# A routed expert block: 32 more tokens by gathered rows, and running sums of time steps through DRAM

**Profiler page.** The page is one execution under the profiler, slowest core; times in us unless marked ns, Lnnn a source line. Parts: engine busy times, 40 slices in busy tenths (PEclk is TensorE's granted clock), DMA queues, the critical chain, the costliest instruction groups (busy, mean ns, idle before and its releaser), DMA issues. The chain is left out here.

```text
span 4914.0 us, 64203 instructions
## 1 busy us (share of the span) xinstructions
PE 4809.2 (98%) x23874; PEld 4158.7 (85%) x23874; DVE 3171.1 (65%) x4182; ACT 1577.4 (32%) x1535; POOL 1308.7 (27%) x549
## 2 busy tenths in 40 slices
PE   8999998999999999999999999999999899999998
PEld 6787777888888877887879999999999788888887
DVE  5666655887888611101158866667774699888888
ACT  3222233333333322212233257832222222222221
POOL 2333331000000043443434452256662011111110
PEclk9999999999999999999999999999999999999999
DMA  3222222222222244334233367899996799888885
GB/s 124 84 81 85 81 105 89 98 88 96 81 93 89 92 150 152 126 126 170 102 122 114 112 226 280 280 322 338 341 336 244 292 340 320 298 301 307 309 298 199
DMA packets 252797, 920.40 MB, mean 187 GB/s; under 512 B 38065, under 2 KB 112433, under 8 KB 175153
## 3 DMA queue, kind: packets, MB, share of 16 engines
q1 hardware_dynamic: 197424, 650.93, 37.8%
q0 software_dynamic: 55296, 268.53, 15.4%
HBM read 840.93 MB, written 78.45 MB: 187 GB/s over the span
## 5 line engine op out<-in xcount | busy, mean ns | idle before, releaser
L201 POOL TENSOR_TENSOR ring_low<-ring_raw,ring_high 128x2048 fp32r<-128x2048 f32 x161 | 748.8, 4651 | 2138.2 <-ACT ring_high L196 2138.2
L219 PE MATMUL rt_acc<-h_high,ring_high 128*128 128x384 f32 (+1 forms) x2304 | 790.6, 343 | 6.2 <-POOL ring_low L201 3.2
L220 PE MATMUL rt_acc<-h_low,ring_high 128*128 128x384 f32 (+1 forms) x2304 | 785.0, 341 | 0.0
L221 PE MATMUL rt_acc<-h_high,ring_low 128*128 128x384 f32 (+1 forms) x2304 | 784.9, 341 | 0.0
L196 ACT ACTIVATE ring_high<-ring_raw 128x2048 fp32r<-128x2048 f32 x336 | 643.6, 1916 | 395.7 <-PE mix_s_acc L221 126.8
L219 PEld LDWEIGHTS rt_acc<-h_high,ring_high 128*128 128x128 f32 x2304 | 433.3, 188 | 19.0 <-DVE h_low L239 5.1
L219 PE MATMUL hg_acc<-h_high,ring_high 128*128 128x512 f32 x1088 | 434.7, 400 | 12.4 <-DVEq L1144 12.4
L221 PEld LDWEIGHTS rt_acc<-h_high,ring_low 128*128 128x128 f32 x2304 | 433.0, 188 | 10.3
L220 PEld LDWEIGHTS rt_acc<-h_low,ring_high 128*128 128x128 f32 x2304 | 433.2, 188 | 9.4
L221 PE MATMUL hg_acc<-h_high,ring_low 128*128 128x512 f32 x1088 | 426.5, 392 | 0.0
L220 PE MATMUL hg_acc<-h_low,ring_high 128*128 128x512 f32 x1088 | 425.1, 391 | 0.0
(11 more groups left out here) (336 smaller groups left out, 9623.3 us busy)
## 6 DMA issues: line engine op xcount, KB each, us to landing
ring_raw<-u_tiles SPq DMA_DIRECT2D x128, 1024.0 KB, 5.0
ring_raw<-v_tiles SPq DMA_DIRECT2D x128, 1024.0 KB, 6.3
ring_raw<-w_hg SPq DMA_DIRECT2D x64, 1024.0 KB, 5.1
ring_raw<-w_ssd SPq DMA_DIRECT2D x48, 1024.0 KB, 4.8
ring_raw<-w_mix_s SPq DMA_DIRECT2D x32, 1024.0 KB, 5.0
ring_raw<-w_mix_h SPq DMA_DIRECT2D x32, 1024.0 KB, 4.8
gelu<-sb_rt_gelu SPq DMA_DIRECT2D x128, 192.0 KB, 4.9
weights_gelu<-gelu SPq DMA_DIRECT2D x32, 768.0 KB, 8.1
```

The source lines that it names most:

```text
L201: nc.gpsimd.tensor_tensor(ring.low[:, slot], ring.raw[:, slot], ring.high[:, slot].bitcast(F32), ALU.subtract).then_inc(ring.low_ready, 1)
L219: nc.tensor.matmul(out, high[:, m], x_high[:, k, tokens], start=(k == 0), stop=False, skip_group_check=True)
L220: nc.tensor.matmul(out, high[:, m], x_low[:, k, tokens], start=False, stop=False, skip_group_check=True)
L221: last = nc.tensor.matmul(out, low[:, m], x_high[:, k, tokens], start=False, stop=(k == KT - 1), skip_group_check=True)
```

**Timings so far.**

| what | value |
|---|---|
| median of 3 runs (lowest to highest) | 4916.67 us (4914.51 to 4918.97) |
| the profiled execution: time, span | 4915.81 us, 4914.0 us |
| busy: TensorE, VectorE, ScalarE, GpSimd | 4809.2 us (98%), 3171.1, 1577.4, 1308.7 us |
| VectorE: one dot of 128 gathered rows (L2104) | 2286 ns, x128 |
| GpSimd: one gather of rows of u (L1632), one indirect add (L1833), one low part (L201) | 1567, 1862, 4651 ns |
| U tile load of 1024 KB, issue to landing | 5.0 us |
| gaps of TensorE at U stage matmuls (L219 in rt_acc, all forms) | 6.2 us in all |

**Computes.**

```python
# SSD: a_cum is the running sum of a*dt inside each chunk of 128 tokens
y_off = einsum('bclgn,bcgrpn,bgrcl->bclgrp', cc, states, exp(a_cum))

# expert layer: 8 heads, 2 x 128 sub-keys, 16 of 16384 experts for each token and head
q = (h @ w_q).reshape(t, 8, 2, 128)
s = einsum('thpd,hpkd->thpk', q, sub_keys)
s1, i1 = top_k(s[:, :, 0], 16);  s2, i2 = top_k(s[:, :, 1], 16)
top_s, pos = top_k(all pairs s1 + s2, 16)
idx = i1 * 128 + i2 at pos;      gate = softmax(top_s)
act = gelu(einsum('td,tkd->tk', h, u[idx]))      # u is 16384 x 2048
out = einsum('tk,tkd->td', gate * act, v[idx])   # v is 16384 x 2048
```

**Change tried.** Of the 384 columns of a U tile, the last 32 tokens are taken out, so a tile has 352. Their 128 (head, k) slots are packed: partition 32r + i holds token i of the 32 and slot r of four, so that one gather of 128 rows serves four slots, 32 gathers in all. Small matmuls (`pick`) move row numbers, gates and places into this packing, and h of these tokens is turned to rows and copied to four partition blocks. The packed dots, and the first 16 of tokens 0 to 127, 48 in all, are fetched and dotted while the heads are routed, six a head; a head now comes with four U tiles instead of two. The gate table phase takes three dots a pair instead of two, and the tiles behind it 1.2 a tile instead of 1.5. The packed gates are multiplied with their GELU before they are added in DRAM, and the output stage reads 1.0 as the GELU of those tokens. In the SSD stage the running sums are made once by four matmuls, stored, and loaded back broadcast for each step; the two matmuls a step that made them are gone.

```diff
+PACK = 32
+COPIES = P // PACK
+DENSE = REST - PACK
+HEAD_COLS = TOPK // COPIES
+PACK_COLS = HK // COPIES
+HEAD_UNITS = 6
+HEAD_KEYS = HEAD_UNITS - 2
+OWN_FIRST = 2
+BATCH = HEAD_COLS + OWN_FIRST
 VGROUP = 4
...
-        sp.dma_start(self.gelu, scratch["gelu"][ds(VGROUP * g, VGROUP)].rearrange("a p t -> p a t")
+        sp.dma_start(self.gelu[:, :, 0:DENSE], scratch["gelu"][ds(VGROUP * g, VGROUP)].rearrange("a p t -> p a t")
...
+            def load_sums(p, c):
+                if c > 1 or type(p) is not int or p > 0:
+                    sp.wait_ge(decayed, NC * p + c)
+                sp.dma_start(sums[:, c % 2], sums_dram[ds(HPG * p, HPG), c * CH:(c + 1) * CH].unsqueeze(0)
+                             .to_broadcast([P, HPG, CH])).then_inc(sums_landed[c % 2], 16)
...
+                if s == 0:
+                    sp.wait_ge(sums_kept, 1)
+                    sp.dma_start(sums_dram, y_sq[0:SSD_HEADS, 1]).then_inc(sums_stored, 16)
+                if s == 2:
+                    sp.wait_ge(sums_stored, 16)
+                if s >= 2:
+                    load_sums(0, s - 2)
...
+                        c = s - 2
+                        act.wait_ge(sums_landed[c % 2], 32 * p + (16 * (c // 2) + 16))
+                        nc.scalar.activation(decay0[:], sums[:, c % 2], ACT.Exp).then_inc(decayed, 1)
 
...
+            def sum_steps():
+                pe.wait_ge(adt_ready, 1)
+                for c in range(NC):
+                    last = nc.tensor.matmul(ps_turn[0:SSD_HEADS, c * CH:(c + 1) * CH], adt[:, c], const["upto"],
+                                            start=True, stop=True)
+                last.then_inc(adt_summed, 1)
...
-                for o, lhs in ((ps_decay, later), (ps_decay0, ones)):
-                    nc.tensor.matmul(o[:], lhs[:], high, start=True, stop=False)
-                    nc.tensor.matmul(o[:], lhs[:], low, start=False, stop=True)
+                nc.tensor.matmul(ps_decay[:], later[:], high, start=True, stop=False)
+                nc.tensor.matmul(ps_decay[:], later[:], low, start=False, stop=True)
...
+            def keep_sums():
+                dve.wait_ge(adt_summed, 1)
+                v.tensor_copy(y_sq[0:SSD_HEADS, 1], ps_turn[0:SSD_HEADS]).then_inc(sums_kept, 1)
                 chain.after(v.tensor_tensor(adt[:], adt[:], adt_high[:].bitcast(F32), ALU.subtract))
...
+            load_of(0, 3)
+            sp.wait_ge(pack_taken, 1)
+            for r in range(1, COPIES):
+                sp.dma_start(h_pack[r * PACK:(r + 1) * PACK], h_pack[0:PACK]).then_inc(pack_copied, 16)
+            with sp.Fori(0, HEADS - 1) as i:
+                load_of(i, 4)
+                load_of(i, 5)
+                store_of(i, 2)
...
-                gather(pool, rows, dram["u_rows"], row_of, k, k % SLOTS).then_inc(gathered[k % SLOTS], 16)
+                q = k + (EARLY_DOTS - EARLY_OWN)
+                pool.wait_ge(dotted, q + 1)
...
+            def fetch_early(q):
+                batch, i = q // BATCH, q % BATCH
+                pool.wait_ge(dotted, q + 1)
+                if i < HEAD_COLS:
+                    pool.wait_ge(pack_kept, batch + 1)
+                    k = HEAD_COLS * batch + i
+                    ins = gather(pool, rows, dram["u_rows"], pack_at, k, q % SLOTS)
+                else:
+                    pool.wait_ge(own_first, 1)
+                    ins = gather(pool, rows, dram["u_rows"], row_of, OWN_FIRST * batch + (i - HEAD_COLS), q % SLOTS)
+                ins.then_inc(gathered[q % SLOTS], 16)
+
...
+            def add_pack(e):
+                head = e // HEAD_COLS
+                if e == 0:
+                    pool.wait_ge(pack_ready, 1)
...
+                pool.indirect_dma_start(added_flat,
+                                        bass.IndirectOffsetOnAxis(ap=pack_added_at[:, e:e + 1], axis=0),
+                                        pack_gate[:, e:e + 1], None, compute_op=ALU.add).then_inc(pack_added[head], 16)
...
+            for n in range(1, FIRST + 2 * FREE_PAIRS + 1):
+                split_low(nc, pool, ring, n % 2, n)
+                batch = (n - 5) // HEAD_UNITS - 1
+                last_batch = batch >= HEADS - 1
+                if (n - 5) % HEAD_UNITS < 3 and 0 <= batch < HEADS - 1 or n in (FIRST + 3, FIRST + 4, FIRST + 5):
+                    for _ in range(BATCH // 3):
+                        fetch_early(early)
+                        early += 1
+            assert early == EARLY_DOTS
             pool.wait_ge(own_ready, 1)
...
+            for f in range(LATE_OWN):
+                fetch(EARLY_OWN + f)
+                if f == 0:
                     pool.wait_ge(added_ready, 1)
-                add_gates(k)
+                for _ in range(2 if f >= LATE_OWN - (HK - LATE_OWN) else 1):
+                    add_gates(regular)
+                    regular += 1
...
+            def turn_pack():
+                pe.wait_ge(h_taken, 1)
+                for k in range(KT):
+                    o = ps_gate[k // 4][0:PACK, k % 4 * P:(k % 4 + 1) * P]
+                    nc.tensor.matmul(o, h[0][:, k, T - PACK:T], ident[:], start=True, stop=False)
+                    last = nc.tensor.matmul(o, h[1][:, k, T - PACK:T], ident[:], start=False, stop=True)
+                last.then_inc(pack_turned, 1)
...
+            def pick(into, src):
+                for r in range(COPIES):
+                    last = nc.tensor.matmul(into(slice(r * PACK, (r + 1) * PACK)), const["ident"][:, P - PACK:P],
+                                            src(slice(r * HEAD_COLS, (r + 1) * HEAD_COLS)), start=True, stop=True,
+                                            skip_group_check=True)
+                return last
+
+            def pick_rows(head):
+                pe.wait_ge(row_ready, head + 1)
+                pick(lambda p: ps_gate[3][p, 0:HEAD_COLS], lambda k: pack_row[:, k]).then_inc(picked, 1)
+
+            def project(n, s, tokens=slice(OWN, T - PACK)):
                 pe.wait_ge(ring.low_ready, ring.base + n + 1)
                 pe.wait_ge(acc_read, n + 1)
                 product(nc, acc[s][:, 0:tokens.stop - tokens.start], ring.high[:, s], ring.low[:, s], h[0], h[1],
                         tokens=tokens).then_inc(ring.used, 1)
 
...
             with pe.Fori(1, HEADS) as i:
-                project(4 * i, 0, slice(0, T))
-                project(4 * i + 1, 1, slice(0, T))
+                project(HEAD_UNITS * i, 0, slice(0, T))
+                project(HEAD_UNITS * i + 1, 1, slice(0, T))
                 match(i, 0)
-                project(4 * i + 2, 0)
+                project(HEAD_UNITS * i + 2, 0)
                 match(i, 1)
-                project(4 * i + 3, 1)
+                project(HEAD_UNITS * i + 3, 1)
+                pick_rows(i - 1)
+                project(HEAD_UNITS * i + 4, 0)
+                project(HEAD_UNITS * i + 5, 1)
...
             ins.then_inc(h_taken, 1)
+            for done in tok_stored:
+                dve.wait_ge(done, 16 * (KT // TOK))
+            dve.wait_ge(pack_turned, 1)
+            for a in range(KT // 4):
+                ins = vec.tensor_copy(h_pack[0:PACK, a * 4 * P:(a + 1) * 4 * P], ps_gate[a][0:PACK])
...
+            def early_dots(n):
+                dve.wait_ge(pack_copied, 16 * (COPIES - 1))
+                for q in range(dots_made[0], dots_made[0] + n):
+                    slot, batch, i = q % SLOTS, q // BATCH, q % BATCH
+                    dve.wait_ge(gathered[slot], 16 * (q // SLOTS) + 16)
+                    with_h, into, k = ((h_pack, pack_dot, HEAD_COLS * batch + i) if i < HEAD_COLS else
+                                       (h_tok[:], dots, OWN_FIRST * batch + (i - HEAD_COLS)))
+                    vec.tensor_tensor_reduce(rows[:, slot], rows[:, slot], with_h, 1.0, 0.0, ALU.mult, ALU.add,
+                                             into[:, k:k + 1]).then_inc(dotted, 1)
...
+            def keep_rows(head):
+                cols = slice(HEAD_COLS * head, HEAD_COLS * (head + 1))
+                dve.wait_ge(picked, head + 1)
+                chain.after(vec.tensor_copy(pack_place[:, cols], ps_gate[3][:, 0:HEAD_COLS]))
+                vec.tensor_copy(pack_at[:, cols], pack_place[:, cols]).then_inc(pack_kept, 1)
...
+                    if s == 0 and head > 1:
+                        early_dots(BATCH - 2)
+                    if s == 1 and head > 0:
+                        keep_rows(head - 1)
...
+                row_numbers(head)
+                if head > 0:
+                    early_dots(2)
...
+            with dve.Fori(0, GATE_PAIRS // 4) as i:
+                for q in range(4):
+                    n = 8 * i + (FIRST + 2 * FREE_PAIRS + 2 * q)
+                    hot_rows(4 * i + q, 0)
+                    hot_rows(4 * i + q, 1)
                     low(n + 1, 1)
-                    take_dot(4 * i + 2 * q, 2 * q, i)
-                    hot_rows(2 * i + q, 2)
-                    hot_rows(2 * i + q, 3)
```

(45 more changed lines are left out.)

157 lines of the change are left out of this document (105 added, 52 removed).

**After the run.** The kernel needs nearly the same time, 0.19% less.

With the change the kernel took 4905.06 us (median of 19 runs, 4897.71 to 4919.11), before it 4916.47 us (19 runs, 4913.27 to 4919.18). The ratio is 0.9981, 95% interval 0.9974 to 0.9987. The forecast of 4842 us, range 4825 to 4868, missed by 63 us.

A forecast was written before the change was run, and what follows sets the result against it. TensorE was taken to bound the kernel wherever the change acts. Its savings of 95 us, less 9 us of added work and 11 us allowed for waits, gave -75 us: 4842 us, range 4825 to 4868.

The forecast's parts named there:

- The price of a column: U stage, 6144 matmuls: 32 fewer columns save 0.0132 us each, -81 us.
- a weight load: Matmuls: a fixed floor from it is not near, 0.106 us each at 128 columns against 0.158 asked by 352.
- The SSD part: SSD stage: 64 matmuls of 512 columns go at 0.2247 us each, -14 us; the sums add 1 us.
- The sum without stalls: TensorE time over the kernel: -95 us saved and +9 us added, before 11 us allowed for waits.
- added TensorE work: New TensorE matmuls: 3.4 us for turning, 5 us for picks, 1 us for the sums.
- the two allowances for waits: 8 us for GpSimd's slot waits in routing and the join's six more dots; 3 us for the gate phase.
- the DMA engines' share: Gate phase: 1 MB more a pair in 18.7 us, about 355 GB/s, near 1.0; 3 us allowed.
- a sum over a head: Routing: VectorE's 34.4 us plus six dots make 48 us, fitting a head of about 54 us less 1.3.
- these stops: Routing: GpSimd's blocking waits for slots come within a microsecond or so of holding up a low part each head.
- The bad case: Stalls of 5 us in each of 16 gate pairs and 3 us a head: 4935 us; chance of slower 0.02.

**Why the prediction was wrong.**

- **The price of a column was right.** Fewer columns a matmul were to save TensorE time in proportion. The forecast took 0.0132 us for 32 columns from the pace of two shapes, 0.1717 us at 384 and 0.2247 at 512. The last pairs ran at 40/252 = 0.1587 us a matmul, as forecast, and a weight load was no floor.
- **The SSD part was right.** 64 matmuls of 512 columns less, forecast as 14 us less 1: the stage behind began 13.5 us earlier, and TensorE's waits in the SSD stage stayed as they were, so the loads of the running sums held up nothing.
- **The sum without stalls was right.** 95 us gained and 9 us of added TensorE work give 4830 us. With the packed adds (the indirect adds of the packed tokens' gates) moved behind the gate phase, and the 48 dots during the routing left out with their fetches kept, the kernel took 4832.26 us.
- **The step that failed: the two allowances for waits, 3 us for the gate phase and 8 us for the routing and the join.** The join is the stretch between the last head's routing and the first gate matmul. They measured 34 us (gate phase of 329.6 us, 295.7 without the packed adds in it) and 39 us (556.3 us from the first U stage matmul to the first gate matmul, 517.3 without the early dots).
- **In the gate phase I weighed the wrong resource.** The forecast named the DMA engines' share, near 1.0 from a third megabyte of rows a pair of U tiles, and never counted GpSimd's indirect operations. (Its 355 GB/s doesn't follow from its own row either: 292 GB/s over 20 us and one more megabyte make 368 over 18.7 us. Without the packed adds the phase moved 356.) A pair has three fetches and three adds, and in most of the phase three packed adds as well, up to nine instead of four. With nothing else changed but those packed adds issued behind the phase, the kernel took 4870.9 instead of 4905.1 us, the phase 295.7 instead of 329.6 us, at 365 GB/s and a DMA share of 0.98 with TensorE at 100 of 100 us. With them in the phase, a round of fetch, add and packed add took 7.8 us where 6.2 were to be had; GpSimd, which had waited for freed slots 210.9 us in the phase before, waited for none; VectorE stood 61.4 us in front of rows not landed; and the one-hot rows behind those dots, from which TensorE makes the gate table, came late. The profile before had the warning: at its means of 1.57 us a gather and 1.86 an indirect add, nine operations and their gaps of 0.3 us come to 18.6 of the 18.7 us of a pair, by estimate.
- **The count of operations is only half of it; the other half is what VectorE does meanwhile.** Two fetches with seven adds a pair are nine operations too, and fitted (phase 295.4 us). In the changed kernel's phase each of the 64 indirect operations that began during a dot or a low part (the subtraction of a weight tile's high part) on VectorE was held until that ended, 112 us in all, while the other 64 kept their shortest times. With two dots a pair it was 53 us. The traces show these meetings; no kernel took them away alone.
- **In the routing the check was a sum over a head, and the sum was no test of order.** 48 us of VectorE work in 54 were to fit, and in the mean they did: VectorE was busy for 311 of 350 us, and with no early dots a head took 54.7 us. With them it took 57 us, and the last head with the join 24 us longer, where the forecast counted six more dots and twelve started in the last 66 us. From the first U stage matmul to the first gate matmul it took 517.3 us with neither fetches nor dots, 517.9 with fetches alone, 537.6 with dots alone, 556 with both. So some 20 us are paid for the dots themselves (24 by the kernels' total times): some start while GpSimd subtracts and take 6.7 instead of 2.3 us, the low parts behind them are pushed back, and the dots of the join stand ahead of the gates. Another 18 us (15 by the totals) are paid where GpSimd stops for a slot to be dotted or for row numbers, with the next low part behind the stop; one such stop of 6.8 us, with two slowed fetches and a slowed low part behind it, made TensorE wait 10.3 us. The forecast had seen these stops and priced them at about a microsecond a head, on a schedule in which nothing was late yet.
- **The bad case was named, and given 0.02.** The forecast said that in-order waits of GpSimd and VectorE could stall TensorE, 5 us a gate pair and 3 us a head. They came at 2.2 us a pair, 2.3 us a head and 24 us at the last head and the join.
- **The lock between the two engines.** The Trainium skill's page "SBUF — State Buffer", section "SBUF: two separate sides", says that VectorE and GpSimd share a pair of ports as "an exclusive lock, not a bandwidth split", which also holds for a VectorE operation with two operands in SBUF against a GpSimd operation that reads SBUF. The trace agrees: the dot has two such operands and took 6.67 instead of 2.28 us where it began during a low part on GpSimd, and that low part, which had begun during a dot, 5.91 instead of 4.62.
- **The clock made each stop dearer.** After a wait of 7.84 us sixteen gate matmuls took 3.78 instead of 1.95 us; the granted clock from 3253.3 to 3257.0 us was 0.50, the 1.2 instead of the 2.4 GHz level, and its mean from 3240 to 3260 us 0.74. TensorE's waits in the phase sum to 24 of the 34 us; that the other 10 are the clock's is an estimate by what is left, not a measurement.

The main cause of the small gain, then: the dots bought fewer TensorE columns with work on GpSimd and VectorE that ran in the same in-order queues as the low parts and the one-hot rows TensorE lives on. Moving the packed adds out of the gate phase and leaving out the early dots gave back 73 us (4905.1 to 4832.3).

**What to carry to other kernels.**

When work is moved off the engine that bounds a stage, write down for each other engine its period in the stage and every operation that the change puts into it, those that only issue transfers included; the DMA engines' share says nothing of the queue that feeds them. A queue with next to nothing of the period left (18.6 of 18.7 us here), or one that waits for another engine ahead of work the bound engine needs, wants a price from rows, not an allowance. Price GpSimd's operations as they run beside VectorE's dots and subtractions, and not as they run alone. Work without a deadline, such as the packed adds here, belongs in a stretch where its queue still waits for others: moving it was worth 34 us.

**What the runs showed of the hardware.**

- An indirect operation's time on GpSimd isn't fixed. A fetch of 128 rows took 0.99 us where it met nothing and 1.78 us in the mean of the changed kernel's gate phase, and a packed add up to 5.47 instead of 1.6 us. In that phase each of the 64 that began during a VectorE operation with two 128x2048 operands (a dot or a low part) ended 0.86 to 0.89 us (fetch), 1.33 to 1.38 (add) or 1.43 to 1.46 (packed add) after such an operation; one that follows at once holds it as well, and none of the other 64 was longer than its shortest time by more than 0.06 us.
- A small VectorE operation can be held by GpSimd too: a cast of 64 values a partition took 4.48 instead of 0.20 us. It began 0.22 us after a low part on GpSimd (2736.18 to 2740.83 us) and ended 0.05 us behind it.

```profile
2736.40 4.48 DVE L2245 CAST gate_table<-gate_table 128x64 f32<-128x64 uint32 x1
```

- The spread of the runs was wider with the stalls: 4897.7 to 4919.1 us over 19 runs with the change, 4913.3 to 4919.2 over 19 before, and 4831.0 to 4834.7 over 4 without packed adds in the phase and early dots. Four runs are few, and what widens it isn't shown.
